# Ten convolved input tiles as products of 512 and 256 columns, with the halves added by VectorE and the taps one tile later

**Profiler page.** The page is one execution under the profiler, slowest core; times in us unless marked ns, Lnnn a source line. Parts: engine busy times, 40 slices in busy tenths (PEclk is TensorE's granted clock), DMA queues, the critical chain, the costliest instruction groups (busy, mean ns, idle before and its releaser), DMA issues.

```text
span 1178.4 us, 18270 instructions
## 1 busy us (share of the span) xinstructions
PE 1165.5 (99%) x6666; PEld 1022.8 (87%) x6666; DVE 898.6 (76%) x1286; ACT 660.3 (56%) x872; POOL 3.0 (0%) x5
## 2 busy tenths in 40 slices
PE   8999999999999999999999999999999999999997
PEld 8889998898888988888888888888888888888885
DVE  6885998887966677777777776777777776777777
ACT  6646664566645567455555545455555545455455
POOL 0000000000000000000000000000000000000000
PEclk9999999999999999999999999999999999999999
DMA  9967646543666546675757566575757566575751
GB/s 346 261 153 191 180 129 164 154 119 110 223 205 183 195 127 175 181 212 179 214 178 203 179 190 191 164 213 178 214 178 202 179 192 187 166 213 178 214 179 71
DMA packets 303628, 217.00 MB, mean 184 GB/s; under 512 B 11383, under 2 KB 264543, under 8 KB 302943
## 3 DMA queue, kind: packets, MB, share of 16 engines
q1 hardware_dynamic: 303262, 215.91, 62.9%
q10 hardware_dynamic: 320, 0.47, 0.1%
HBM read 214.27 MB, written 2.10 MB: 184 GB/s over the span
## 4 chain that ended last, share of the span: by engine, by line
PE 92%; DVE 5%; issue 1%; ACT 1%; DMA 0%; DVEq 0%; ACTq 0%
PE bank L1461 32%; PE bank L1467 17%; PE bank L1433 10%; PE bank L1435 10%; PE bank L1434 10%; PE bank L1436 2%; PE bank L1614 2%; PE bank L1437 2%; PE bank L1438 2%; DVE lo L829 1%; PE bank L1552 1%; PE bank L1583 1%; DVE arena L1055 1%; PE bank L1490 1%; PE bank L1497 1%
## 5 line engine op out<-in xcount | busy, mean ns | idle before, releaser
L829 DVE TENSOR_TENSOR lo<-raw,hi 128x2048 fp32r<-128x2048 f32 x195 | 446.0, 2288 | 112.8 <-ACT hi L400 104.7
L400 ACT CAST hi<-raw 128x2048 fp32r<-128x2048 f32 x194 | 370.5, 1915 | 95.9 <-PE bank L1435 95.6
L1461 PE MATMUL bank<-ux,hi 128*128 128x512 f32 x1696 | 406.2, 391 | 0.0
L1461 PEld LDWEIGHTS bank<-ux,hi 128*128 128x128 f32 x1696 | 312.3, 188 | 61.2 <-DVE arena L1360 0.2
L1467 PEld LDWEIGHTS bank<-ux,lo 128*128 128x128 f32 x1696 | 217.2, 191 | 8.9 <-issue 1.0
L1467 PE MATMUL bank<-ux,lo 128*128 128x256 f32 x1696 | 221.2, 283 | 0.0
L1433 PE MATMUL bank<-hi,ch 128*128 128x512 f32 x462 | 180.7, 391 | 0.0
L1434 PE MATMUL bank<-lo,ch 128*128 128x512 f32 x462 | 179.5, 389 | 0.0
L1435 PE MATMUL bank<-hi,cl 128*128 128x512 f32 x462 | 179.5, 388 | 0.0
L783 ACT COPY arena<-bank 128x256 f32<-128x256 f32 x88 | 32.9, 374 | 195.1 <-PE bank L1467 195.0
L1339 DVE SCALAR_TENSOR_TENSOR arena<-arena,vecs 128x255 f32<-128x255 f32 (+1 forms) x176 | 85.0, 483 | 24.4 <-DVE arena L1339 3.6
(11 more groups left out here) (274 smaller groups left out, 1014.9 us busy)
## 6 DMA issues: line engine op xcount, KB each, us to landing
raw<-in_ffn_w_up_dram SPq DMA_DIRECT2D x88, 1024.0 KB, 5.8
raw<-in_ffn_w_down_dram SPq DMA_DIRECT2D x44, 1024.0 KB, 5.1
raw<-in_w_in_dram SPq DMA_DIRECT2D x28, 1024.0 KB, 5.6
raw<-in_w_out_dram SPq DMA_DIRECT2D x16, 1024.0 KB, 5.3
raw<-in_cross_wkv_dram SPq DMA_DIRECT2D x7, 1024.0 KB, 10.0
arena<-in_x_dram SPq DMA_DIRECT2D x4, 1024.0 KB, 8.6
raw<-in_cross_wq_dram SPq DMA_DIRECT2D x4, 1024.0 KB, 5.5
raw<-in_cross_wo_dram SPq DMA_DIRECT2D x4, 1024.0 KB, 5.3
```

What stands on the lines that cost most here:

```text
L400: a.mark(act.copy(hi[:, n % RING, :], raw[:, n % RING, :]), S("hi_ready"))
L829: d.mark(dve.tensor_tensor(lo[:, n % RING, :], raw[:, n % RING, :], hi[:, n % RING, :].bitcast(F32), ALU.subtract), S("lo_ready"))
L1461: pe.matmul(bank[b][:, :], hi[:, s, k * P:(k + 1) * P], ux[:, k, :, :].rearrange("p a b -> p (a b)"), start=(k == 0), stop=False)
```

**Starting point.**

| What | Value |
|---|---|
| Time, median of 3 runs | 1181.08 us |
| Span of the profiled execution | 1178.4 us |
| PE busy, share of the span | 1165.5 us, 99% |
| DVE busy, share of the span | 898.6 us, 76% |
| ACT busy, share of the span | 660.3 us, 56% |
| 120.8 to 126.6 us: DVE busy, ACT busy | 5.59 us, 4.67 us |
| 133 to 139 us: DVE busy, ACT busy | 5.72 us, 2.94 us |
| 153 to 161 us: DVE busy, ACT busy | 7.72 us, 3.77 us |
| 171 to 181 us: PE busy, DVE busy | 9.48 us, 9.93 us |

**Reference program.**

```python
proj = u @ w_in[l]                      # u: 256 tokens x 2048
z, xbc, dt_raw = split(p_ssm, ...)      # xbc: 1280 columns, ten tiles of 128
def causal_dwconv(x, w, b):             # four taps along the 256 tokens
    xp = jnp.pad(x, ((0, 0), (k_w - 1, 0), (0, 0)))
    return sum(xp[:, k:k + seq] * w[k] for k in range(k_w)) + b
xbc = jax.nn.silu(causal_dwconv(xbc, conv_w, conv_b))
xs, b_in, c_in = split(xbc, ...)        # tiles 0-5, 6-7, 8-9
cb = einsum('bcign,bcjgn->bcijg', cc, bc)   # needs tiles 6 to 9
```

**Modification.** The ten tiles run as `wide_product`. ScalarE copies the upper half of the bank to `convraw` (`conv_low`), VectorE adds the lower half to it (`conv_sum`), and ScalarE makes the first tap from `convraw` in SBUF, waiting for that sum. VectorE's other taps of tile n move to loop round n + 1, SiLU to round n + 2; the last tile's taps come after the split of tile 27. Semaphores of the dt work are merged.

```diff
+            def conv_low(n):
+                wait_product(n)
+                a.mark(act.copy(convraw[:, n % RING, :], bank[n % 3][:, T:2 * T]), S("conv_low"))
             def conv_first(n):
                 c = n - N_XBC
-                wait_product(n)
-                if c >= RING:
-                    act.wait_ge(S("xbc_ready").sem, c - RING + 1)
-                a.mark(act.activation(convacc[:, n % RING, :], bank[n % 3][:, 0:T], ACT.Identity,
+                act.wait_ge(S("conv_summed").sem, c + 1)
+                a.mark(act.activation(convacc[:, n % RING, :], convraw[:, n % RING, :], ACT.Identity,
                                       scale=..., bias=...), S("conv_first"))
-                a.mark(act.copy(convraw[:, n % RING, :], bank[n % 3][:, 0:T]), S("tile_taken"))
...
             for n in range(N_XBC, N_XBC + 10):          # ScalarE
                 split(n + 2)
...
+                conv_low(n)
+                if n > N_XBC + 1:
+                    conv_silu(n - 2)
                 conv_first(n)
-                if n > N_XBC:
-                    conv_silu(n - 1)
             for n in range(N_QKV, N_QKV + 6):
                 split(n + 2)
                 if n == N_QKV:
+                    conv_silu(n - 2)
                     conv_silu(n - 1)
...
+            def conv_sum(n):                             # VectorE
+                dve.wait_ge(S("conv_low").sem, n - N_XBC + 1)
+                d.mark(dve.tensor_tensor(convraw[:, n % RING, :], bank[n % 3][:, 0:T], convraw[:, n % RING, :], ALU.add), S("conv_summed"))
             def conv_rest(n):
                 c = n - N_XBC
-                dve.wait_ge(S("tile_taken").sem, TAKEN_XBC + c + 1)
+                dve.wait_ge(S("conv_first").sem, c + 1)
...
-                conv_rest(n)
+                conv_sum(n)
+                if n > N_XBC:
+                    conv_rest(n - 1)
                 if n == 24:
                     feature_scale("ckv", cq_raw[:, 4:6, :], 2, rtmp_b)
...
             split(N_QKV + 2)
+            conv_rest(N_QKV - 1)
             feature_lo("cq", cq_raw, 4, ch, cl, V_CQ)
...
             def w_in_tile(n, mid=None):                  # TensorE
-                if N_KRDT <= n - 3 < N_QKV:
-                    pe.wait_ge(S("tile_taken").sem, TAKEN_XBC + n - 3 - N_KRDT)
+                if n - 3 == N_KRDT:
+                    pe.wait_ge(S("tile_taken").sem, TAKEN_XBC)
+                elif N_XBC <= n - 3 < N_QKV:
+                    pe.wait_ge(S("conv_summed").sem, n - 3 - N_XBC + 1)
                 else:
                     pe.wait_ge(S("tile_summed").sem, summed(n - 3))
-                if n < N_QKV:
-                    ready(n)
-                    tile_product(n, n % 3, mid=mid)
-                else:
-                    wide_product(n, n % 3, mid=mid)
+                wide_product(n, n % 3, mid=mid)
```

More of the change, by code:

```diff
@@ L607, in _ @@
                 if n == 16:
-                    act.wait_ge(S("dt_abs").sem, 1)
-                    a.mark(act.activation(dt_rows[0:SSM_H, 2, :], dt_rows[0:SSM_H, 2, :], ACT.Exp), S("dt_exp"))
-                    a.mark(act.activation(row12[:, 2:3], row12[:, 1:2], ACT.Exp), S("a_exp"))
+                    act.wait_ge(S("dt_vec").sem, 1)
+                    a.mark(act.activation(dt_rows[0:SSM_H, 2, :], dt_rows[0:SSM_H, 2, :], ACT.Exp), S("dt_act"))
+                    a.mark(act.activation(row12[:, 2:3], row12[:, 1:2], ACT.Exp), S("dt_act"))
                 if n == 18:
-                    act.wait_ge(S("dt_w").sem, 1)
-                    a.mark(act.activation(dt_rows[0:SSM_H, 3, :], dt_rows[0:SSM_H, 3, :], ACT.Ln), S("dt_ln"))
+                    act.wait_ge(S("dt_vec").sem, 2)
+                    a.mark(act.activation(dt_rows[0:SSM_H, 3, :], dt_rows[0:SSM_H, 3, :], ACT.Ln), S("dt_act"))
                 if n == 22:
@@ L1077, in _ @@
                     go(dve.tensor_scalar(r2, r0, -1.0, None, ALU.mult))
-                    go(dve.tensor_tensor(r2, r2, r0, ALU.min), S("dt_abs"))
+                    go(dve.tensor_tensor(r2, r2, r0, ALU.min), S("dt_vec"))
                     go(dve.tensor_scalar(r0, r0, 0.0, None, ALU.max))
@@ L1083, in _ @@
                 if n == 17:
-                    dve.wait_ge(S("dt_exp").sem, 1)
+                    dve.wait_ge(S("dt_act").sem, 1)
                     go(dve.tensor_scalar(r3, r2, 1.0, None, ALU.add))
-                    go(dve.tensor_scalar(r1, r3, -1.0, None, ALU.add), S("dt_w"))
+                    go(dve.tensor_scalar(r1, r3, -1.0, None, ALU.add), S("dt_vec"))
                     go(dve.tensor_scalar(acum[H, :], r1, 0.0, None, ALU.is_equal))
@@ L1090, in _ @@
                 if n == 19:
-                    dve.wait_ge(S("dt_ln").sem, 1)
+                    dve.wait_ge(S("dt_act").sem, 3)
                     go(dve.tensor_tensor(r3, r3, acum[H, :], ALU.add))
@@ L1096, in _ @@
                 if n == 20:
-                    dve.wait_ge(S("a_exp").sem, 1)
+                    dve.wait_ge(S("dt_act").sem, 2)
                     go(dve.tensor_scalar(r1, r0, row12[:, 2:3], -1.0, ALU.mult, ALU.mult))
@@ L2014 @@
 TAKEN_XBC = 1
-TAKEN_U = TAKEN_XBC + 10
+TAKEN_U = TAKEN_XBC
 N_SSD = 27
```

**Predicted.** TensorE's chain was taken to bound the kernel: VectorE 11.5 us late plus about 10 us of tail makes TensorE stand about 21.5 us, less at most 1 us, plus perhaps 1 or 2 us of clock: 1203 us, range 1195 to 1209.

**Effect.** The edit cost 1.9% of the run time.

The changed kernel takes 1202.74 us (median of four runs, 1202.52 to 1203.24) against 1181.05 us before in the same comparison: a ratio of 1.0186, 95% interval 1.0172 to 1.02. It is 21.7 us slower; the profiled span grew from 1178.4 to 1200.7 us.

The account below looks back on a forecast made before the run.

Parts of the forecast that it names:

- TensorE gains nothing by the new shape: Ten convolved tiles on TensorE: a wide tile takes 5.78 us, narrow tiles start 5.76 us apart, so no gain.
- A circle between VectorE and ScalarE costs each round idle time: Convolution rounds: VectorE idles some 0.9 us each, a round grows about 1.3 us, VectorE 11.5 us late at its last.
- The last tile's taps come behind other work: End of stage: older taps (1.5), scaling and memsets (5.7), split (2.2) come first; about 10 us later, TensorE stands about 21.5.
- The clock costs 1 or 2 us: TensorE after its idle time: a slower clock may cost 1 or 2 us.
- At most 1 us is given back later, and nothing else takes the delay up: Rounds after 26: at most 1 us returns, where TensorE waited for VectorE near 180 us; the remaining chain is TensorE's.
- The added VectorE work is not the main cause: VectorE in the ten tiles: one addition of 0.42 us per tile on a full engine; the order is worse.
- The strongest other side: ScalarE's split runs ahead, the delay is taken up before round 26's wait, leaving about 1181 us; chance of same 0.04.

**Why the prediction was right.**

The forecast was slower, 1203 us within 1195 to 1209; measured were 1202.74 us. The main cause is the order of the work: the last of ten SiLU outputs came 21.2 us late (it started at 186.72 us instead of 165.49), and TensorE, which needs all ten, stood 16.9 us in one wait for it. With ScalarE's split put ahead of the first tap, the kernel took 1191.94 us; with only the last tile's taps put back ahead of the norm scaling, 1195.74 us; with both, 1184.31 us, against 1180.47 us for the kernel before in the same comparison. Wide products and ten additions were in all three.

The delay can be taken apart from the starts of three matmuls in TensorE's timeline: the first of the ten tiles, the first `cb` product, and the first of the next round (all in us; the last two columns are the distances between them):

| Kernel | Ten tiles | `cb` | Next round | Tiles to `cb` | `cb` to next round |
|---|---|---|---|---|---|
| before | 100.16 | 166.05 | 173.02 | 65.89 | 6.97 |
| before, one more addition per tile | 100.09 | 168.00 | 176.53 | 67.91 | 8.53 |
| changed | 99.93 | 187.28 | 196.45 | 87.35 | 9.17 |
| changed, split ahead of the tap | 100.55 | 176.98 | 185.39 | 76.43 | 8.41 |
| changed, last taps early | 101.38 | 180.96 | 190.14 | 79.58 | 9.18 |
| changed, both | 101.41 | 170.09 | 179.33 | 68.68 | 9.24 |

Counted from the first of the ten tiles, the `cb` products came 21.5 us late. The split ahead of the tap takes 10.9 us of that back, the last taps early 7.8 us, and both together 18.7 us, which is their sum; 2.8 us are left.

**TensorE gains nothing by the new shape: off by about 2 us, without effect here.** The forecast set 5.78 us for a wide tile against 5.76 us for a narrow one. Its 5.78 us is the time of a wide tile to its very end, and its 5.76 us the distance from one narrow tile to the next. In TensorE's timeline of the changed kernel (L1473 the 512-column part, L1479 the 256-column part) wide tiles follow each other 5.57 us apart:

```profile
105.52 3.82 PE L1473 MATMUL bank<-ux,hi 128*128 128x512 f32 x16
109.17 2.08 PE L1479 MATMUL bank<-ux,lo 128*128 128x256 f32 x16
111.08 3.82 PE L1473 MATMUL bank<-ux,hi 128*128 128x512 f32 x16
```

So a wide tile is 0.19 us shorter than a narrow one, some 1.9 us in ten. The kernel does not get them, since TensorE then waits for the last SiLU. That its busy time grew all the same, from 1165.5 to 1167.2 us, fits this gain and the slower clock together: behind TensorE's waits one tile took 1.7 us longer, and the stretch from the `cb` products on 2.2 us.

**A circle between VectorE and ScalarE costs each round idle time: right, and the sum fits partly by luck.** The first tap waited for VectorE's sum, ScalarE's next split stood behind that tap in its program, and VectorE's next split needed it. The forecast was 0.9 us of idle time per round; seven of the nine later splits show 1.08 to 1.10 us, the other two 1.95 and 2.47. The 2.47 us stand in the round that has no older taps to do meanwhile; of the 1.95 us, 1.14 stay when the split comes ahead of the tap, and 0.86 us stood there before the change. That is 12.0 us of idle time instead of about 8. Each of the nine sums also pushes the next start back by 0.34 us, some 15 us together; about 1.7 us of old idle time and 1.5 us for one set of taps that had moved past this point come off, where the forecast took off 1 to 2 us. VectorE's split of round 24 began at 173.18 us instead of 161.73: 11.45 us late, where the forecast said 11.5. The page "PSUM — Partial Sum Buffer" of the Trainium skill (section "Engine vs sequencer instructions") says that the queues of ScalarE and VectorE are strict first-in-first-out. The trace agrees: ScalarE's split began 0.51 us after the start of the tap in front of it, and ahead of that tap ScalarE stood idle for 3.96 us. With the split ahead of the tap, the 1.1 us vanish from VectorE's middle rounds and 10.2 us come back, as the difference of 11.5 us and 21.7 us over the kernel before.

**The last tile's taps come behind other work: right.** The forecast added the taps of the tile before, 5.7 us of scaling and memsets and a 2.2 us split, and had TensorE stand about 21.5 us; the last SiLU was 21.2 us late. TensorE did not stand that long at one point: 16.9 us went to this SiLU and 4.5 us to two earlier waits for late work of VectorE and ScalarE, which the forecast did not name. Taken alone, bringing the last taps forward gave 6.4 us back (15.3 us over the kernel before instead of 21.7), and the two repairs together 17.9 us. That is 1.2 us more than their sum, where the starts of `cb` add up. The whole times hold two more things: the ten tiles begin between 99.93 and 101.41 us in these traces, and the clock costs between 1.4 and 2.3 us behind the wait.

**The clock costs 1 or 2 us: right in kind, a little small.** The granted clock read 0.50 of full speed, the 1.2 GHz level, at the end of TensorE's wait and in the `cb` products behind it (windows view of the changed kernel: length, busy time and count of PE, PEld, DVE, ACT, POOL, then granted clock, DMA share, GB/s):

```profile
181.00:187.00 6.00, 0.00 (x0) 0.00 (x0) 5.46 (x10) 0.28 (x1) 0.00 (x0) 0.50 0.06 12
187.30:190.20 2.90, 2.90 (x9) 2.54 (x10) 1.65 (x4) 2.70 (x4) 0.00 (x0) 0.50 1.12 310
190.20:194.70 4.50, 4.50 (x18) 3.61 (x18) 3.18 (x3) 0.00 (x0) 0.00 (x0) 0.81 0.03 5
194.70:200.00 5.30, 5.30 (x34) 4.77 (x34) 3.11 (x8) 3.34 (x3) 0.00 (x0) 1.00 0.72 195
```

From the first `cb` product to the first matmul of the next round TensorE took 9.17 us in the changed kernel:

```profile
187.28 1.19 PE L1733 MATMUL bank<-arena 128*128 128x256 f32 x2 [16.86 <-ACT arena L599]
...
189.84 4.86 PE L1473 MATMUL bank<-ux,hi 128*128 128x512 f32 x16
194.54 2.07 PE L1479 MATMUL bank<-ux,lo 128*128 128x256 f32 x16
196.45 0.28 PE L1745 MATMUL bank<-acum_h,pick 128*128 128x256 f32 x1
```

Before the change it took 6.97 us:

```profile
166.05 0.67 PE L1723 MATMUL bank<-arena 128*128 128x256 f32 x2
...
173.02 0.28 PE L1735 MATMUL bank<-acum_h,pick 128*128 128x256 f32 x1
```

That is 2.2 us more for the same work. "TensorE: Matmul & The Clock Gate" in the Trainium skill (Part 1, "What's actually happening") says that the slow clock is the default and that activity lifts it. The trace agrees: 0.50 behind the long wait, 0.81 in the product that followed, 1.00 after it.

**At most 1 us is given back later, and nothing else takes the delay up: right.** The two rounds behind the one above took TensorE 14.41 us before the change (from 173.02 to 187.43 us), with two waits of 0.5 us together for VectorE's dt rows in them, and 13.34 us after (196.45 to 209.79), without these waits: 1.07 us came back. With the 21.5 us to `cb` and the 2.2 us of the clock that makes 22.6 us, and the span from the first of the ten tiles to the end grew by 22.5 us.

**The added VectorE work is not the main cause: right.** One more addition per tile in the kernel before costs 1.9 us (ratio 1.0015, interval 1.0005 to 1.0025). With both repairs the changed kernel is 3.8 us over the kernel before. Its traced execution accounts for 4.0 us: `cb` 2.8 us late, and 2.3 us of slow clock behind the wait of 4.5 us that is left, less the 1.07 us that come back. For the kernel before with the additions the same sum is 2.0 + 1.6 - 1.07, or 2.5 us in the execution that was traced. So in either kernel the slow clock behind a short wait is a good part of the cost.

**The strongest other side**, that ScalarE's split runs ahead and the delay is taken up before the products that need all ten tiles, leaving 1181 us, did not come about: ScalarE did not pass its own tap, and 16.9 us of waiting remained.

**What to carry to other kernels.**

When an operation on one in-order engine is made to wait for a second engine, read what stands behind it in the first engine's program and whether the second engine needs that: here an addition of 0.42 us in each of ten rounds cost about 10 us in all because a 1.9 us split stood behind the tap that waited for it. When work is put off by a round, follow the last one to its consumer, since the final taps landed behind some 8 us of unrelated work with TensorE waiting on them. Compare two matmul shapes by the distance from one tile to the next, for both alike: here the new shape gave TensorE 0.19 us per tile and gave VectorE, which was as full, 0.42 us more work per tile, so the gain ended in a wait.

**What the runs showed of the hardware.**

Short waits were enough for the clock to fall, and in the two cases below the lower reading comes only after TensorE had begun to work again. In the changed kernel a wait of 3.6 us stands ahead of the 512-column part of one tile, which then took 5.49 us, where the same part two tiles later took 3.82 us. The granted clock read 1.00 in the wait, 0.61 from 150.35 to 153.00 us and 0.75 from there to 155.70 us. The rows are from TensorE's timeline:

```profile
149.56 0.45 PE L1722 MATMUL bank<-tab,arena 12*128 12x12 f32 x5 [3.63 <-DVE arena L902]
...
150.35 5.49 PE L1473 MATMUL bank<-ux,hi 128*128 128x512 f32 x16
...
164.70 3.82 PE L1473 MATMUL bank<-ux,hi 128*128 128x512 f32 x16
```

Here these 1.7 us cost nothing, since TensorE waited for the last SiLU afterwards. In the kernel before with one more addition per tile, a wait of 1.9 us did the same: the granted clock read 1.00 in the wait and over the next 1.3 us, and 0.51 from 169.30 to 172.00 us.

```profile
168.00 0.67 PE L1724 MATMUL bank<-arena 128*128 128x256 f32 x2 [1.88 <-ACT arena L597]
...
169.30 5.48 PE L1462 MATMUL bank<-ux,hi 128*128 128x512 f32 x16
```

The price did not grow with the wait. From `cb` to the next round, 6.97 us at full clock, TensorE lost 1.6 us behind a wait of 1.9 us, 2.3 us behind 4.5, 2.2 us behind 9.1, 1.4 us behind 12.3 and 2.2 us behind 16.9 us.
